# The bidirectional scan of a hybrid trunk: split fp32r projection, one y product per head, y parked in DRAM

**Trace summary.** One profiled execution on the slowest core, in us unless ns is written; L12 is line 12 of the kernel. 1 busy time (PEld: TensorE's weight loads), 2 busy tenths in 40 slices (PEclk: granted clock), 3 DMA queues, 4 the chain that ended last, 5 costly groups with the idle time before them and its releaser, 6 DMA issues. The chain is left out here.

```text
span 4412.8 us, 60234 instructions
## 1 busy us (share of the span) xinstructions
PE 4118.9 (93%) x21972; PEld 3734.2 (85%) x21972; DVE 3259.6 (74%) x6127; ACT 1611.6 (37%) x2864; POOL 1914.0 (43%) x1108
## 2 busy tenths in 40 slices
PE   7989999999999999869999798899999999999997
PEld 7779999899988989757777678799998998988886
DVE  5967799799868878736556635428997997887886
ACT  3131333577623323232222222313336775332322
POOL 1214577655445545302121232236676553444552
PEclk9999999999999999989899899999999999999998
DMA  6543477899999999701010023225778999999994
GB/s 234 199 148 144 166 265 256 307 364 368 329 356 341 379 363 344 261 24 46 26 45 29 34 76 115 91 89 210 253 265 326 365 369 334 349 359 379 346 347 163
DMA packets 394897, 1043.97 MB, mean 237 GB/s; under 512 B 23537, under 2 KB 195825, under 8 KB 389873
## 3 DMA queue, kind: packets, MB, share of 16 engines
q1 hardware_dynamic: 282736, 635.28, 40.0%
q0 software_dynamic: 112000, 406.90, 25.2%
HBM read 918.22 MB, written 123.21 MB: 236 GB/s over the span
## 5 line engine op out<-in xcount | busy, mean ns | idle before, releaser
L1554 PE MATMUL ov_p<-acts_p,wide_v_p 128*128 128x448 f32 x6144 | 1272.6, 370 | 43.8 <-DVE acts_p L1625 33.2
L1554 PEld LDWEIGHTS ov_p<-acts_p,wide_v_p 128*128 128x128 f32 x6144 | 1168.2, 190 | 147.9 <-DVE acts_p L1625 40.1
L525 PE MATMUL he_p<-h_p,wide_early_p 128*128 128x448 f32 x3456 | 710.2, 367 | 2.1 <-POOL wide_early_p L1076 2.1
L525 PEld LDWEIGHTS he_p<-h_p,wide_early_p 128*128 128x128 f32 x3456 | 648.1, 188 | 58.5 <-issue 4.0
L525 PE MATMUL hl_p<-h_p,wide_late_p 128*128 128x448 f32 x2688 | 576.0, 371 | 15.6 <-DVE wide_late_p L1470 15.6
L525 PEld LDWEIGHTS hl_p<-h_p,wide_late_p 128*128 128x128 f32 x2688 | 500.0, 189 | 52.9 <-issue 16.0
L1076 POOL TENSOR_TENSOR wide_early_p<-ring,wide_early_p 128x1024 fp32r<-128x1024 f32 x144 | 363.3, 2523 | 249.0 <-ACT wide_early_p L1138 247.3
L1595 ACT ACTIVATE acts_p<-hidden_in_p 128x448 fp32r<-128x448 f32 x256 | 148.1, 579 | 854.1 <-DVE hidden_in_p L1621 853.8
L1309 POOL DMA_INDIRECT rows_v_p<-in_v,ids_p x136 | 240.0, 1764 | 231.0 <-DVE acc_p L1327 188.1
L1327 DVE SCALAR_TENSOR_TENSOR acc_p<-rows_v_p,weight_p,acc_p 128x1024 f32<-128x1024 f32 x262 | 335.2, 1279 | 5.7
L1138 ACT ACTIVATE wide_early_p<-ring 128x1024 fp32r<-128x1024 f32 x144 | 152.7, 1061 | 481.1 <-PE he_p L525 451.8
(11 more groups left out here) (324 smaller groups left out, 6738.7 us busy)
## 6 DMA issues: line engine op xcount, KB each, us to landing
ring<-in_stream SPq DMA_DIRECT2D x162, 2048.0 KB, 10.8
hidden_in_p<-hidden SPq DMA_DIRECT2D x64, 896.0 KB, 16.4
gbuf_p<-gates SPq DMA_DIRECT2D x64, 832.0 KB, 12.2
hidden<-gelu_early_p SPq DMA_DIRECT2D x144, 224.0 KB, 4.7
gates<-staged_p SPq DMA_DIRECT2D x14, 2048.0 KB, 7.9
hidden<-gelu_late_p SPq DMA_DIRECT2D x112, 224.0 KB, 4.7
gates<-kept_p SPq DMA_DIRECT2D x12, 2048.0 KB, 7.9
ada_ineven_in<-in_ada_rows SPq DMA_DIRECT2D x16, 1024.0 KB, 5.0
```

The lines of the kernel that those rows point to most:

```text
L525: last = nc.tensor.matmul(out, lhsT=w, rhs=rhs[:, c, part, cols_], start=start and n == 0, stop=stop and n == 2)
L1554: last = nc.tensor.matmul(outs[d][:, 0:DENSE], lhsT=wide[:, s, w_part, d * P:(d + 1) * P], rhs=acts[:, s, a_part, :], start=begin, stop=end)
```

**Starting point.**

| What | Value |
|---|---|
| Time of the profiled execution | 4414.33 us |
| Its span in the trace | 4412.8 us, mean granted clock 0.965 |
| TensorE, VectorE, ScalarE, GpSimd busy over the span | 93%, 74%, 37%, 43% |
| A steady stretch of the scan, 2115 to 2181 us | TensorE busy 63.18 us of 66, VectorE 37.91, ScalarE 13.12, GpSimd 9.92, granted clock 0.94 |
| The last group, 2460 to 2527 us | TensorE busy 40.89 us of 67, VectorE 49.83, granted clock 0.85 |
| The z stage, 2527 to 2660 us | TensorE busy 114.22 us of 133, DMA share 0.18 |

**Computes.**

```python
def ssd_mixer(h, ...):                 # h (T, 1024)
    proj = h @ w_in                    # z 2048, x 2048, B 8x128, C 8x128, dt 64
    xbc = silu(dwconv_centred(xbc, conv_w) + conv_b)
    dt = softplus(dt_raw + dt_bias); A = -exp(a_log)
    y_f, s_f = ssd_scan(xs, dt[:, :, 0], A[0], Bm, Cm, init_f)
    y_b, s_b = ssd_scan(flip(xs), flip(dt[:, :, 1]), A[1], ...)
    y = y_f + flip(y_b) + xs * d_skip
    y = rmsnorm(y * silu(z), norm_w)
    return y @ w_out, s_f, s_b

def ssd_scan(x, dt, A, B, C, init):    # chunks of 128 tokens, 32 heads in 8 groups
    cb = einsum("bclgn,bcsgn->bgcls", Cc, Bc)
    m = cb[:, :, None] * exp(segsum(dA))
    y_diag = einsum("bgrcls,bcsgrp->bclgrp", m, x * dt)
    y_off = einsum("bclgn,bcgrpn,bgrcl->bclgrp", Cc, st_in, exp(acum))
    return y_diag + y_off, final
```

**Change tried.** The weight blocks of the scan are no longer used as fp32: ScalarE casts a block to its high part, VectorE subtracts to get the low part, and TensorE makes three fp32r products (high·high, high·low, low·high) with a split h2. That h2 comes from the norm stage, where the dt product is made too, and the z stage uses the same h2. The chain from dt to the decays is issued inside the scan's block, beside the first projection blocks. Both directions' masked dt steps are summed into one weight per head: ScalarE writes the forward step, VectorE adds the backward one and multiplies by C·B and by the decays, and one product per head with the unscaled x gives y, into two PSUM banks in turn. Y of a group goes to a double-buffered SBUF tile and from there to DRAM; the z stage loads all of it back before it gates.

```diff
+        def y_parked(g):
+
+            return gates_dram[g].rearrange("p k t -> p (k t)")[:, 0:TILES * GW]
...
+        def norm_and_dt(h2, pdt):
+
+            W64 = 2 * HEADS
+            DT_N = 96
+            with ExitStack() as ph:
+                temps = sb("norm_temps", [P, 2 * NCH, TOK], into=ph)
+                wdt_s = sb("wdt_s", [P, NCH + 1, W64], into=ph)
+                front = NormFront(temps, [(h2, slice(0, TOK))], scale_of(scale_mix[1]), shift_of(SH1, 1))
...
+                    @block.tensor
+                    def _(pe):
+                        front.sums(pe)
+                        pe.wait_ge(wdt_loaded, 16)
+                        pe.wait_ge(pad_ready, 1)
+                        pe.wait_ge(norm_sems[4], front.before + NCH)
+                        wdt_row = wdt_s[:, :, :].rearrange("p c h -> p (c h)")
+                        for t in range(TILES):
+                            for c in range(NCH):
+                                nc.tensor.matmul(pdt[:, t * W64:t * W64 + DT_N], lhsT=front.whole[:, c, t * P:(t + 1) * P],
+                                                 rhs=wdt_row[:, c * W64:c * W64 + DT_N], start=c == 0, stop=c == NCH - 1)
...
-                CBm = sb("CBm", [P, 2, P], into=ph)
-                mix = sb("mix", [P, 2, 2, HPG, P], into=ph)
+                mix = sb("mix", [P, TILES, HPG, P], into=ph)
...
+                        def body(n, j, after):
+
+                            sp.wait_ge(blocks_used, n(4, first + 4))
+                            load_half(sp, j, n(4, first + SLOTS))
+
+                            sp.wait_ge(S["y_used"], n(TILES, TILES + 1))
+                            sp.dma_start(y_parked(n(1, 0)), y_rows[:, j, :, :].rearrange("p t n -> p (t n)")).then_inc(y_stored[j], 16)
+
+                        groups(sp, body)
...
-                        def project_block(n, half, b, of_next):
-
-                            k = b + (4 if of_next else 0)
-                            if b == 0:
-
-                                pe.wait_ge(half_loaded[half], n(8, (8 if of_next else 0) + 16 * (first // SLOTS) + 16 - 8 * half))
+                        def project_block(n, b, ahead):
+
+                            k = b + 4 * ahead
+                            pe.wait_ge(blocks_used, n(4, first + k + 1))
                             pe.wait_ge(S["copied"], n(4, k + 1))
                             for c in range(NCH):
-                                for h in range(2):
-                                    last = mm(ps[h][:, 0:HALF_TOK], lhsT=ring[:, HALF_RING * half + b, c * P:(c + 1) * P],
-                                              rhs=hT[:, c, HALVES[h]], start=c == 0, stop=c == NCH - 1)
-                            last.then_inc(blocks_used, 1)
+                                last = split_matmuls([bank[:, 0:HALF_TOK] for bank in ps], wide[:, b % 2, 0, c * P:(c + 1) * P],
+                                                     wide[:, b % 2, 1, c * P:(c + 1) * P], [(h2, part) for part in HALVES], c,
+                                                     c == 0, c == NCH - 1)
+                            last.then_inc(S["proj"], 1)
...
+                                    pe.wait_ge(S["off_used"], n(SAMPLE_TILES, t + 1))
                                     mm(p_off[:, 0:GW], lhsT=bc[:, j, 1, tok], rhs=SF[:, t, :], start=True, stop=True)
                                     mm(p_off[:, GW:2 * GW], lhsT=bc[:, j, 1, tok], rhs=SB[:, t, :], start=True,
                                        stop=True).then_inc(S["off"], 1)
+                                if t > 0:
+                                    pe.wait_ge(S["y_used"], n(TILES, t))
                                 pe.wait_ge(S["mixed"], n(TILES, t + 2))
                                 for h in range(HPG):
-
-                                    out = p_y[:, h * HEADDIM:h * HEADDIM + YN]
-                                    for d in range(2):
-                                        last = mm(out, lhsT=mix[:, t % 2, d, h, :], rhs=xdt[:, t % 2, d, h * HEADDIM:h * HEADDIM + YN],
-                                                  start=d == 0, stop=d == 1)
+                                    last = mm(y_bank[t % 2][:, h * HEADDIM:h * HEADDIM + YN], lhsT=mix[:, t, h, :],
+                                              rhs=tokm[:, t, h * HEADDIM:h * HEADDIM + YN], start=True, stop=True)
...
+                        pe.wait_ge(dA_done, 1)
+                        f, b = dA[:, :, 0:HEADS], dA[:, :, HEADS:W64]
+                        for at_, m, rhs in ((IN_F, LE, f), (OUT_F, GT, f), (IN_B, GE, b), (OUT_B, LT, b),
+                                            (ALL_F, ONES, f), (ALL_B, ONES, b)):
+                            last = mm(sums_of(at_), lhsT=masks[:, m, :], rhs=rhs, start=True, stop=True)
+                        last.then_inc(dec_done, 1)
...
+                        def hi_block(n, b, ahead, half):
+
+                            act.wait_ge(half_loaded[half], n(8, 8 * ahead + 16 * (first // SLOTS) + 16 - 8 * half))
+                            a(wide[:, b % 2, 0, :], ring[:, HALF_RING * half + b, :], ACT.Copy).then_inc(S["his"], 1)
...
+                                    if b < 2:
+                                        hi_block(n, b + 2, 1, 1 - j)
+                                    elif after > 1:
+                                        hi_block(n, b - 2, 2, j)
...
+                            def step_f(t):
+                                for h in range(HPG):
+                                    last = a(mix[:, t, h, :], masks[:, LE, :], ACT.Copy, scale=dt[:, t, bass.ds(n(HPG, h), 1)])
+                                last.then_inc(S["stepped"], 1)
+
+                            step_f(0)
+                            step_f(1)
+                            next_copy(0)
+                            next_silu(0)
+                            step_f(2)
+                            next_copy(1)
+                            next_silu(1)
+                            step_f(3)
+                            step_f(4)
...
+                        hi_block(at_start, 0, 0, 0)
+                        hi_block(at_start, 1, 0, 0)
+                        a(negA[:, :], row("a_log"), ACT.Exp).then_inc(dt_act, 1)
+                        act.wait_ge(dt_act, 2)
+                        a(t2[:, :, :], t2[:, :, :], ACT.Exp).then_inc(dt_act, 1)
+                        act.wait_ge(dt_act, 4)
+                        a(t3[:, :, :], t1[:, :, :], ACT.Ln).then_inc(dt_act, 1)
                         for b in range(4):
-                            copy_block(lambda per, k: k, b, 0)
+                            copy_block(at_start, b, 0)
+                            hi_block(at_start, (b + 2) % 4, b // 2, b // 2)
                             if b < 3:
-                                silu_block(lambda per, k: k, 0, b, 0, channel_block(lambda per, k: k, b, 0))
+                                silu_block(at_start, 0, b, 0, channel_block(at_start, b, 0))
+                        act.wait_ge(dec_done, 1)
+                        for at_ in (IN_F, OUT_F, IN_B, OUT_B, ALL_F, ALL_B):
+                            a(decay[:, :, at_:at_ + HEADS], sums_of(at_), ACT.Exp).then_inc(dec_exp, 1)
...
+                        def lo_block(n, b, ahead, half):
+
+                            dve.wait_ge(S["his"], n(4, b + 4 * ahead + 1))
+                            v.tensor_tensor(wide[:, b % 2, 1, :], ring[:, HALF_RING * half + b, :],
+                                            wide[:, b % 2, 0, :].bitcast(F32), ALU.subtract).then_inc(blocks_used, 1)
...
+                            def both_steps(t):
+
+                                dve.wait_ge(S["stepped"], n(TILES, t + 1))
+                                for h in range(HPG):
+                                    D.did(v.scalar_tensor_tensor(mix[:, t, h, :], in0=masks[:, GE, :],
+                                                                 scalar=dt[:, t, bass.ds(n(HPG, HEADS + h), 1)], in1=mix[:, t, h, :],
+                                                                 op0=ALU.mult, op1=ALU.add))
+
                             def weights(t):
 
-
-                                for d in range(2):
-                                    D.did(v.tensor_tensor(heads(xdt[:, t % 2, d, 0:GW]), heads(tokm[:, t, 0:GW]),
-                                                          hd(dt, t, d * HEADS), ALU.mult))
+                                D.settle(dve)
                                 dve.wait_ge(S["cb"], n(TILES, t + 1))
-                                dve.wait_ge(S["mixed"], n(TILES, t + 1))
-                                D.did(v.tensor_tensor(CBm[:, 0, :], p_cb[:, 0:P], masks[:, LE, :], ALU.mult))
-                                D.did(v.tensor_tensor(CBm[:, 1, :], p_cb[:, 0:P], masks[:, GE, :], ALU.mult))
-                                D.settle(dve)
+                                D.did(v.tensor_tensor(mix[:, t, :, :], mix[:, t, :, :], bcast(p_cb[:, 0:P], 1, HPG), ALU.mult))
```

(116 more changed lines are left out.)

65 lines of the change are left out of this document (38 added, 27 removed).

**Estimate beforehand.** The prediction took TensorE to set the pace in the seven scan groups that also project, VectorE in their last tiles. Savings of 50 + 15 + 12 + 4 = about 81 us gave 4338 us, with 4312 to 4372 us 8 times in 10.

**Effect.** New time over old: 0.9828, so faster.

The changed kernel takes 4338.78 us (median of 4 runs, 4334.66 to 4353.69) against 4416.57 us before (median of 4, 4401.72 to 4419.71): a ratio of 0.9828, 95% interval 0.9804 to 0.9852. The profiled executions have spans of 4333.1 and 4412.8 us, and the same mean clock of 0.965.

The account below looks back on a forecast made before the run.

Parts of the forecast that it names:

- The forecast's 50 us: Scan's projection blocks: split fp32r products take 7.2 us instead of 9.0 us a block, saving about 50 us over the scan.
- some 15 us of the 41: Scan's y products: TensorE's work halves by 41 us, but VectorE paces the last tiles, so only some 15 us count.
- the exchange of xdt and CBm for masked steps: VectorE's work in the scan's tiles: xdt and the CBm pair give way to four masked steps, nearly evenly.
- about 5 us a group: VectorE in the scan: four new low-part subtractions a group cost it about 5 us.
- 12 us: Start of the scan: the 15 us dt chain before the first projection goes beside the opening blocks, saving 12 us.
- net 4 us: Split of h before z, at least 5 us, disappears; the split next to the norm adds a few back: net 4 us.
- parking y is hidden: Y's 5 MB of transfers run behind TensorE's work, and z's first four blocks hide the reload.
- The forecast's strongest way to a slower kernel: VectorE paces every scan group, blocks await low parts: 11 us a group more, about 4490 us; slower by over 0.2%: 0.04.

**Why the prediction was right, and where its sum was not.**

The forecast was 4338 us, the measured median 4338.78 us. That the two meet within 1 us is luck. The forecast's terms added up to 81 us; the mixer, where all of the change lies, got shorter by 66.8 us, and most of the rest was the unchanged code around it, which took 12.9 us less in this profile and varies by 15 us between profiles of the same instructions. The parts measured below, 43.2 us for the split, 14 us for what remained with the projection in fp32, 7.6 us for the dt chain and 1 us for the split of h, add up to 66 us.

**The main cause.** The split projection, with 43.2 of the mixer's 66.8 us. TensorE is busy 32.28 of 33.0 us while a group projects the next one's blocks, so a shorter block reaches the end. A block of 32 fp32 records (16 products of 320 columns) took 8.62 us, its 48 fp32r products take 7.13 us. With the projection alone put back to fp32, casts kept, TensorE's projection time rose by 43.9 us and the mixer by 43.2 us. Leaving out VectorE's subtractions alone shortened the mixer by 10.5 us, so against an fp32 projection that needs none of them the split is worth some 33 us, an estimate from these two figures that no run isolates. The forecast's 50 us (1.8 us a block, less a little for waits) came from dividing busy time by blocks, 9.0 us each, which included blocks at a lower clock, the first of all with 11.75 us; the difference at full clock is 1.49 us a block, 48 us in all. The Trainium skill, "FP8 and Floating Point Precision", section "TensorE Precision Notes", says that true fp32 makes four passes through the array; the trace agrees with that order: 539 ns for an fp32 product (8.62 us / 16) are 3.6 times the 149 ns of an fp32r product (7.13 us / 48).

**The y products: the step that failed.** The forecast counted "some 15 us of the 41" that TensorE saves by one product per head instead of two. The work went, 83.0 to 41.8 us, but given the rest of the change it was worth nothing: with each product made twice again the mixer took 745.7 us against 747.2 us. The reading that VectorE paces the last tiles was right, and it should have been carried through: where another engine sets the pace, none of the saving counts.

A gain of about the forecast size did come from the same part of the code, through a wait that the forecast did not name. With the projection in fp32 the period was 69.9 us, still 2.4 us under the 72.4 us of before, six times 14 us. Before, y of all tiles went to one PSUM bank: TensorE's 16 records for a group's last tile began 0.13 us after VectorE had read the tile before, took 2.0 us at full clock and 3.7 us at the low level, and VectorE waited for them. From its last but one addition of y to the last it took 3.56 us. In the changed kernel, with two banks and half the products, it takes 0.92 us, and that is 2.64 us a group, 16 us in six. With one bank again it was 1.81 us, and the period rose from 64.8 to 65.5 us; with the products doubled again 1.0 us. Either of the two removes most of this wait, so taking back one alone shows little; one bank with doubled products in the changed kernel was not run. The 2.64 us are more than the 2.4 us: VectorE's other changes nearly cancel, with 0.8 us saved in the rest of the last tiles, 0.3 us saved ahead of the fourth block, and 1.35 us more in the passage to the next group. That the forecast's 15 us stood near this gain is luck too.

**VectorE's new work.** The forecast called the exchange of xdt and CBm for masked steps nearly even. It nearly was: 109.0 us in those lines before (35.0 + 22.5 + 51.5), 117.9 us after (63.5 + 27.2 + 27.2). For the low parts it named about 5 us a group, and measured they are 5.8 us (46.2 us in eight groups). Neither is free on the path: without the subtraction the mixer took 736.7 us, 10.5 us less, and without the masked backward steps 729.3 us, 17.9 us less. VectorE's busy time rose from 44.2 to 50.9 us a group, so part of what TensorE was spared came back as waits, 4.25 us in one passage between groups for the state weights.

**The dt chain.** The forecast took 12 us off for moving the 15 us chain from dt to the first projection beside the opening blocks; measured were 7.6 us: with the chain ahead of the opening blocks again the first block came 14.4 us later but the first block of the loop only 8.0 us later. The decays are summed on TensorE after the fourth opening block and exponentiated after that, so VectorE idled 8.02 us for them. The step that was mis-sized is "12 us": the end of the chain, not its beginning, sits on the path.

**The split of h and parked y.** One split of h serves the scan and z now; forecast net 4 us, measured about 1: z's first product comes 6.5 us sooner after the scan, but the norm stage, which now makes the split, and the casts before the first block are 5.3 us longer (61.8 us to the first block with the chain in its old place, against 56.5 us). That parking y is hidden was right: the z stage took 154.8 us both times.

**The other side.** The forecast's strongest way to a slower kernel, VectorE pacing every group with each block waiting for its low part, did not occur. In the scan TensorE waited 4.2 us for a low part, once, ahead of the first block, and a group became 7.5 us shorter, not 11 us longer.

**What to carry to other kernels.**

Before counting a saving, ask for each place in the loop which engine finishes last there; a saving counts in full where its engine does (43.2 of 43.9 us) and not at all where another does (0 of 35 us). Where two edits remove the same wait, as a second bank and half the products did here, taking back one at a time shows almost nothing, and what is left over belongs to both; the interval in the trace (3.56 to 0.92 us) shows it. When a serial chain is moved beside other work, look at where its last link joins the path, since half of the gain can be lost there. And split a measured total by the stretch that was edited: here 12.9 of 79.7 us lay in code that nobody had touched, and hid that the sum was 14 us too high.

**What the runs showed of the hardware.**

With more work TensorE had the higher clock. Over the six periods the mean granted clock was 0.90 in the changed kernel and 0.94 with every y product made twice, at the same period of 64.8 us. In one passage between groups, from the last y product to the next block, it was 0.57 against 0.79, and a pair of transposes took 0.69 us in the first kernel and 0.44 us in the second: time at the low level (1.2 GHz) where TensorE had stood waiting before. The difference cost nothing here, since VectorE holds the first part of the passage: from the last addition of y to the first state product it took 8.65 us in both (2207.25 to 2215.90 us, and 2209.61 to 2218.26 us), and from there to the next block 3.2 us in both. This second part is TensorE's own, and in both kernels it ran at the low level. There the level does count: in the kernel before, the same state products took 1.83 us from the first of them to the next block where the granted clock was 1.0 (from 2041.45 us), and 3.50 us where it was 0.5 (from 2186.49 us). So a clock that falls after work was taken off an engine is no sign by itself that the time suffers; it depends on whether that engine's own work ends the stretch.

Small VectorE operations with two inputs in SBUF can be held up by GpSimd. The four masked steps of a tile take 1.13 us in the first row, and 2.70 us in the second, where GpSimd makes its spans from 2197.09 us on. Over the whole scan of the changed kernel, 25 of the 160 steps began while GpSimd was making spans. Each of them ended 0.15 us after GpSimd's operation did, whether it then had taken 0.45 us or 1.18 us; of the other 135, 133 took 0.33 to 0.35 us. The product with C·B, which reads one of its inputs from PSUM, took 0.68 to 0.69 us with GpSimd at work and without (timeline of the changed kernel, VectorE and GpSimd):

```profile
2192.29 1.13 DVE L2114 SCALAR_TENSOR_TENSOR mix<-masks,dt,mix 128x128 f32<-128x128 f32 x4
...
2197.03 2.70 DVE L2114 SCALAR_TENSOR_TENSOR mix<-masks,dt,mix 128x128 f32<-128x128 f32 x4
```

```profile
2197.09 2.23 POOL L1825 TENSOR_TENSOR spans<-masks,dA 128x512 f32<-128x512 f32 x2 [7.76 <-PE p_t L1867]
```

The Trainium skill, "SBUF — State Buffer", section "SBUF: two separate sides", says that VectorE and GpSimd share a port pair as an exclusive lock, also for a VectorE operation with two SBUF inputs when the GpSimd operation reads SBUF too, and that the loser is blocked. The 1.57 us between the two rows agree with it, and so does the 0.15 us from GpSimd's end to the end of each step that it held up.
